# Normalising attention probabilities inside their transposition: diagonal products on TensorE instead of scalings on VectorE

## The chip, the cores and the metric

The kernel runs on one core of a Trainium2 chip. The metric is the device time of one execution in microseconds, the median over the runs shown. All data are float32.

## The reference, cut to what matters

One inference step through two layers for a group of 512 latent tokens (the sample) and one of 128 context tokens (the prompt), model width 1024. The second layer has two attention mixers, grouped-query attention (4 heads) and multi-head latent attention (4 heads). Both call the same block:

```python
def block_attention(q, k, v, scale):
    def one_block(qblk):
        s = jnp.einsum('bqhgd,bkhd->bhgqk', qblk, kf) * scale
        p = jax.nn.softmax(s, axis=-1)
        return jnp.einsum('bhgqk,bkhe->bqhge', p, vf)
```

A sample query reads 640 keys (512 latent and 128 context), a prompt query 128. The result is multiplied by a gate and goes through an output projection, a norm and the residual. The change concerns only how the softmax's division by the row sum meets the product with the values.

## The kernel before, in words

The program is written engine by engine: each engine has its list of instructions in a fixed order, and semaphores connect them. Nothing reorders them. PSUM is used as a ring of 8 banks of 128x512; every filling of a bank has a running number f, TensorE waits until the bank is free (`wait_free`), raises `full` when it has written, and the reader raises `free`. `wait_full` and `wait_drained` wait for these.

The attention stage has ten units in the order of `UNITS`: sample heads 0 to 3, the prompt's heads 0 to 3 together (unit 4), sample heads 4 to 7 (units 5 to 8), the prompt's heads 4 to 7 (unit 9). For a sample unit the 512 queries are four groups g of 128, and each group has a row of 640 keys. Two buffers hold the unnormalised and then normalised probabilities (`prob[u % 2]`, queries on the partitions), two the transposed ones (`probT[u % 2]`, keys on the partitions). All of them are views of the large tile `phase`, under which name the profile lists them.

- TensorE computes scores(0) and scores(1), and then for each unit u: turn_probabilities(u), scores(u + 2), values(u). Behind units 4 and 6 it also spreads gate rows over the partitions (`spread_gates`: 8 products of the all-ones matrix with a 128x128 diagonal matrix, two banks of four). Scores fill 5 banks in a sample unit, a turn 5, values 1; in a prompt unit it is one each. A turn is 4 transposes to a bank, 20 in a sample unit and 4 in a prompt unit (`turn4`, L1229). Every product goes through the helper `mm`, L1108. Behind the last unit stands the output projection.
- VectorE takes the row maxima of the scores (L2163 to L2172), forms the reciprocals of the row sums (L2179, L2182), scales the probabilities of the four groups by them (L2185, one instruction of 128x640 for each), and multiplies the values by the gate (L2193, L2195). It runs maxima(u + 2), normalise(u + 2), gate_output(u).
- ScalarE takes exponentials out of PSUM with their sums (L1078, L1081), and copies the transposed probabilities out of PSUM (L1091, take_probT). It runs exponentials(0) and (1), and then take_probT(u), exponentials(u + 2).

TensorE's turn of unit u waits until VectorE has scaled all four groups (`prob_ready`), and its values until ScalarE has emptied the turn's last bank. ScalarE's exponentials of unit u wait until TensorE has written the last bank of the turn of unit u - 2, since both use the same `prob`.

Of the kernel before, what the change touches and what calls it, by code (L numbers as in the profile page):

```python
# [19 lines left out]
ALU = mybir.AluOpType  # L20
# [3 lines left out]
P = 128  # L24
# [3 lines left out]
NT = (LS + LP) // P  # L28
# [3 lines left out]
H = 4  # L32
# [39 lines left out]
UNITS = [("sample", 0), ("sample", 1), ("sample", 2), ("sample", 3), ("prompt", 0),  # L72
         ("sample", 4), ("sample", 5), ("sample", 6), ("sample", 7), ("prompt", 4)]
# [132 lines left out]
def program(nc, a, out, consts):  # L206

    start = fill_starts(FILLS)
    ctx = ExitStack()
    with ctx:  # L210
# [15 lines left out]
        ident = sb("ident", [P, P])  # L226
# [15 lines left out]
        rsum = sb("rsum", [P, 2, 4])  # L242
# [6 lines left out]
        def view(at, *shape):  # L249
            n = int(np.prod(shape))  # L250
            v = phase[:, at:at + n]
            if len(shape) == 1:
                return v
            names = "abcd"[:len(shape)]
            return v.rearrange(f"p ({' '.join(names)}) -> p {' '.join(names)}",
                               **{k: s for k, s in zip(names, shape)})
# [95 lines left out]
        vm, kpT = hflat[:, 0:3072].rearrange("p (t n) -> p t n", t=NT + 1), hflat[:, 3072:3072 + TOK + P]  # L352
        prob = [view(0, H, 640), view(2560, H, 640)]
        probT = [view(7936, NT, 512), view(10496, NT, 512)]


        GE, BE, CS, EG, NEG, TOT, KDF, GL, T0, T1, T3 = range(11)
# [70 lines left out]
        prob_ready = sem("prob_ready")  # L428
# [7 lines left out]
        units = unit_fills(start["att"])  # L436
        last_tr = [g["levels"][-1] + 3 * len(g["chains"]) - 1 for g in inv_groups]

        def bank(f):
            return ps[:, f % BANKS, :]  # L440

        def wait_full(eng, f):
            eng.wait_ge(bank_full[f % BANKS], f // BANKS + 1)

        def wait_free(eng, f):
            if f >= BANKS:
                eng.wait_ge(bank_free[f % BANKS], f // BANKS)

        def wait_drained(eng, f):
            eng.wait_ge(bank_free[f % BANKS], f // BANKS + 1)  # L450

        def full(f):
            return bank_full[f % BANKS]
# [652 lines left out]
        def _(pe):  # L1106
# [17 lines left out]
            f = start["film"]  # L1124
# [7 lines left out]
            f = start["vectors"]  # L1132
# [7 lines left out]
            for o in range(2):  # L1140
                for t in range(NT):
                    for s in range(2):
                        f = start[f"filt{o}"] + 2 * t + s
# [81 lines left out]
            def turn4(f, src):  # L1225

                wait_free(pe, f)
                for h in range(H):
                    ins = nc.tensor.transpose(bank(f)[:, h * P:h * P + P], src(h), idn)  # L1229
                ins.then_inc(full(f), 1)  # L1230
# [19 lines left out]
            for o in range(2):  # L1250
                f = start[f"fft{o}"]
# [4 lines left out]
                for j in range(8):  # L1256
                    kt, part, odd = j // 4, (j % 4) // 2, j % 2
                    wait_free(pe, f)
                    for k in range(2):
                        ins = mm(bank(f), dft[:, 2 * odd + k, part * 256 + kt * P:part * 256 + kt * P + P],  # L1260
                                 hy_v[:, 2 * odd + k, :], k == 0, k == 1)
# [6 lines left out]
                if o == 0:  # L1268
                    f = start["ab"]
                    pe.wait_ge(ab_in, 48)  # L1270
                    wait_free(pe, f)
                    for t in range(NT):
                        for k in range(KD):
                            ins = mm(bank(f)[:, 16 * t:16 * t + 16], hT[:, k, toks(t)], abw[:, k, :], k == 0, k == KD - 1)
# [3 lines left out]
                f = start[f"fft{o}_back"]  # L1278
# [7 lines left out]
                if o == 0:  # L1286
                    for t in range(TS):
                        wait_free(pe, f)
                        for k in range(4):
                            ins = mm(bank(f), idft[:, k, toks(t)], Y[t // 2][k], k == 0, k == 3)  # L1290
# [4 lines left out]
                    for k in range(2):  # L1295
                        ins = mm(bank(f), idft_p[:, k, :], Yp[k], k == 0, k == 1)
                    ins.then_inc(full(f), 1)
                else:
                    for m in range(4):
                        wait_free(pe, f)  # L1300
                        for odd in range(2):
                            for k in range(4):
                                ins = mm(bank(f)[:, odd:LS:2], Y[odd][k][:, m * P:m * P + P],
                                         idft[:, k, odd * 256:odd * 256 + 256], k == 0, k == 3)
# [4 lines left out]
                    for m in range(4):  # L1309
                        for k in range(2):  # L1310
                            ins = mm(bank(f)[:, m * P:m * P + P], Yp[k][:, m * P:m * P + P], idft_p[:, k, :],
                                     k == 0, k == 1)
# [35 lines left out]
            f = start["cumsum"]  # L1348
# [27 lines left out]
            for g in inv_groups:  # L1376
# [4 lines left out]
                for l, b in enumerate(LEVELS):  # L1381
                    fl = g["levels"][l]
                    for n, (t, d) in enumerate(chains):
# [3 lines left out]
                        for h in range(H):  # L1387
                            ins = mm(bank(fl + n)[:, h * 64:h * 64 + 64], LT[t][:, d, h * P:h * P + P],
                                     Tv[:, h, :, d, :])
                        ins.then_inc(full(fl + n), 1)  # L1390
                    for n, (t, d) in enumerate(chains):
# [4 lines left out]
                        for h in range(H):  # L1396
                            ins = mm(bank(fl + nch + n)[:, h * 64:h * 64 + 64],
                                     Uinv[:, 2 * t + d, h * P:h * P + P], Xl[t][:, d, h * 64:h * 64 + 64])
# [10 lines left out]
            for i, s in enumerate(SCAN):  # L1409
# [3 lines left out]
                for d in range(2):  # L1413
# [7 lines left out]
                    for h in range(H):  # L1421
                        ins = mm(bank(fs + d)[:, h * P:h * P + P], kT[:, h, toks(tt[d])], St[:, d, h * P:h * P + P])
                    ins.then_inc(full(fs + d), 1)
                for d in range(2):
                    wait_free(pe, fs + 2 + d)
                    for h in range(H):
                        ins = mm(bank(fs + 2 + d)[:, h * P:h * P + P], qT[:, h, toks(tt[d])],
                                 St[:, d, h * P:h * P + P])
                    ins.then_inc(full(fs + 2 + d), 1)
                for d in range(2):  # L1430
                    wait_drained(pe, fs + d)
                    wait_free(pe, fs + 4 + d)
                    for h in range(H):
                        ins = mm(bank(fs + 4 + d)[:, h * P:h * P + P], Uinv[:, 2 * tt[d] + d, h * P:h * P + P],
                                 rr[:, d, h * P:h * P + P])
                    ins.then_inc(full(fs + 4 + d), 1)
                for d in range(2):
# [3 lines left out]
                    for h in range(H):  # L1441
                        ins = mm(bank(fs + 6 + d)[:, h * P:h * P + P], kd[:, d, h * P:h * P + P],
                                 vn[:, d, h * P:h * P + P])
                    ins.then_inc(full(fs + 6 + d), 1)
                for d in range(2):
                    wait_free(pe, fs + 8 + d)
                    for h in range(H):
                        ins = mm(bank(fs + 8 + d)[:, h * P:h * P + P], intraT[:, 2 * tt[d] + d, h * P:h * P + P],
                                 vn[:, d, h * P:h * P + P])
# [23 lines left out]
            for j in range(6):  # L1473
# [3 lines left out]
                for t in range(NT):  # L1477
# [3 lines left out]
                    f = start["in_tm"] + NT * j + t  # L1481
                    wait_free(pe, f)
                    for k in range(KD):
                        ins = mm(bank(f)[:, 0:n], hT[:, k, toks(t)], wchunk(i)[:, k, 0:n], k == 0, k == KD - 1)
                    ins.then_inc(full(f), 1)
            for j in range(4):
                f = start["in_g"] + 3 * j
                project_cm(f, chunk_of[f + 2])

            for t in range(NT + 1):  # L1490
                f = start["tr_att"] + 3 * t
# [19 lines left out]
            for h in range(H):  # L1511
                f = start["q_nope"] + h
                wait_free(pe, f)
                for k in range(2):
                    ins = mm(bank(f), qw[:, k, h, 0:P], mqT[:, k, 0:LS], k == 0, k == 1)
                ins.then_inc(full(f), 1)
            f = start["q_nope"] + H
            wait_free(pe, f)
            for h in range(H):
                for k in range(2):  # L1520
                    ins = mm(bank(f)[:, h * P:h * P + P], qw[:, k, h, 0:P], mqT[:, k, LS:TOK], k == 0, k == 1)
            ins.then_inc(full(f), 1)
            for t in range(NT):
                f = start["q_pe"] + t
                wait_free(pe, f)
                for k in range(2):
                    ins = mm(bank(f)[:, 0:WC], mqT[:, k, toks(t)], qw[:, k, :, P:P + ROPE], k == 0, k == 1)
                ins.then_inc(full(f), 1)
            for h in range(H):
                f = start["k_nope"] + h  # L1530
                wait_free(pe, f)
                mm(bank(f), kw[:, h, 0:P], ckvT[:, 0:LS]).then_inc(full(f), 1)
            for g in range(2):
                f = start["k_nope"] + H + g
                wait_free(pe, f)
                for h in range(2):
                    ins = mm(bank(f)[:, h * WC:h * WC + WC], kw[:, 2 * g + h, 0:P], ckvT[:, LS:TOK + P])
                ins.then_inc(full(f), 1)
            for t in range(NT + 1):
                f = start["v_up"] + t  # L1540
                wait_free(pe, f)
                mm(bank(f), ckvT[:, toks(t)], kw[:, :, P:2 * P]).then_inc(full(f), 1)
            for t in range(NT):
                f = start["tr_qpe"] + t
# [5 lines left out]
                for h in range(H):  # L1550
                    ins = nc.tensor.transpose(bank(f)[0:ROPE, h * P:h * P + P], qpe[:, t, h * ROPE:(h + 1) * ROPE], idn)
# [27 lines left out]
            def turn_probabilities(u):  # L1579
                kind, h0 = UNITS[u]  # L1580
                pe.wait_ge(prob_ready, 4 * u + 4)
                f = units[u]["t"]
                n = 5 if kind == "sample" else 1
                for k in range(n):
                    turn4(f + k, lambda g: prob[u % 2][:, g, k * P:k * P + P])

            def values(u):
                kind, h0 = UNITS[u]
# [33 lines left out]
        def _(dve):  # L1622
# [8 lines left out]
            tt, ts, stt = nc.vector.tensor_tensor, nc.vector.tensor_scalar, nc.vector.scalar_tensor_tensor  # L1631
# [14 lines left out]
            for layer in range(2):  # L1646
                for n, (c0, c1) in enumerate(((0, LS), (LS, TOK))):
                    f = start["film"] + 2 * layer + n
# [15 lines left out]
            for o in range(2):  # L1664
                for t in range(NT):
                    f = start[f"filt{o}"] + 2 * t
                    pl = plus[o][:, t, :]
                    for s, taps in enumerate((plus, minus)):
                        wait_full(dve, f + s)
                        ins = tt(taps[o][:, t, :], bank(f + s), window[:, t, :], ALU.mult)  # L1670
# [121 lines left out]
            for n, dst in enumerate((hy_v, hy_x1)):  # L1792
                for t in range(NT):
                    f = start["tr_hy"] + NT * n + t
# [5 lines left out]
            for o in range(2):  # L1800
                f = start[f"fft{o}"]
                if o == 0:
                    wait_full(dve, start["tr_hy"] + 2 * NT - 1)
                for kt in range(2):
# [15 lines left out]
                    ins = tt(q, q, p_sq, ALU.add)  # L1820
                    if kt == 0:
                        chained(ins)
                        tt(q[0:1, 0, :], q[0:1, 0, :], mid_rows[0:1, 0, :], ALU.subtract)
                        ins = tt(q[0:1, 1, :], q[0:1, 1, :], mid_rows[0:1, 1, :], ALU.add)  # L1824
# [17 lines left out]
                if o == 0:  # L1842
                    f = start["ab"]
# [3 lines left out]
                f = start[f"fft{o}_back"]  # L1847
# [52 lines left out]
            f = start["cumsum"]  # L1900
# [128 lines left out]
            for i, s in enumerate(SCAN):  # L2029
# [9 lines left out]
                for d in range(2):  # L2039
                    f = fs + d  # L2040
                    wait_full(dve, f)
                    for h in range(H):
                        ins = stt(rr[:, d, h * P:h * P + P], bank(f)[:, h * P:h * P + P], sc(NEG, d, h),  # L2043
                                  v_tm[:, tl[d], h * P:h * P + P], ALU.mult, ALU.add)
                    ins.then_inc(free(f), 1)
                for d in range(2):
                    f = fs + 2 + d
                    wait_full(dve, f)
                    for h in range(H):
                        oh = o_acc[:, tl[d], h * P:h * P + P]  # L2050
                        ins = stt(oh, bank(f)[:, h * P:h * P + P], sc(EG, d, h), oh, ALU.mult, ALU.add)  # L2051
                    ins.then_inc(free(f), 1)
                    wait_drained(dve, f)
                for d in range(2):
                    f = fs + 4 + d
# [4 lines left out]
                for d in range(2):  # L2060
                    f = fs + 6 + d
# [5 lines left out]
                for d in range(2):  # L2067
                    f = fs + 8 + d
# [14 lines left out]
            for n, t in enumerate(NORM_ORDER):  # L2083
                f = start["tr_o"] + n
# [89 lines left out]
            def normalise(u):  # L2174
                kind, h = UNITS[u]
                f = units[u]["s"]
                if kind == "sample":
                    wait_drained(dve, f)
                    chained(tt(ssum[:, u % 2, 1, :], ssum[:, u % 2, 0, :], ssum[:, u % 2, 1, :], ALU.add))  # L2179
                else:  # L2180
                    wait_drained(dve, f)
                chained(nc.vector.reciprocal(rsum[:, u % 2, :], ssum[:, u % 2, 1, :]))  # L2182
                width = 640 if kind == "sample" else P
                for g in range(4):
                    ts(prob[u % 2][:, g, 0:width], prob[u % 2][:, g, 0:width], rsum[:, u % 2, g:g + 1], None,  # L2185
                       ALU.mult).then_inc(prob_ready, 1)

            def gate_output(u):
                kind, h = UNITS[u]
# [49 lines left out]
```

## Time and profile before

| | |
|---|---|
| median of 3 runs | 1207.32 us |
| lowest and highest | 1203.03 and 1209.61 us |
| the profiled execution | 1207.92 us, its span 1206.1 us |
| mean granted clock of TensorE | 0.951 |
| TensorE busy | 1108.1 us, 92% |
| VectorE busy | 617.3 us, 51% |
| ScalarE busy | 308.3 us, 26% |

The span is from the first to the last instruction of the profiled execution; times in the rows below are counted from its start. PE is TensorE's matmuls, PEld its loads of the stationary operand, DVE VectorE, ACT ScalarE, POOL GpSimd. Matmuls overlap, so the mean of one is longer than the distance between two starts; for a rate, starts are to be compared. The granted clock is 1.0 at 2.4 GHz and 0.5 at 1.2 GHz.

### The profile page before, as it was taken

What the parts mean: (1) busy time and instruction counts of PE and PEld (TensorE: products, weight loads), DVE (VectorE), ACT (ScalarE), POOL (GpSimd) and SP (SyncE); (2) the same over time, 40 slices, a digit from 0 to 9 for tenths busy, and PEclk for the clock granted to TensorE, in tenths of its full rate; (3) what the DMA queues carried; (4) which work ended last, traced back from release to release, by engine and by line L of the source; (5) the groups of instructions that cost most, each with busy time, mean ns of one, the idle gap of its engine ahead of it and who ended that gap; (6) DMA issues with size and microseconds to landing.
All of it is one profiled execution on the core that took longest, in us unless ns stands there. A gap on an engine that the chain in (4) does not pass through costs nothing.

```text
span 1206.1 us, 13374 instructions
## 1 busy us (share of the span) xinstructions
PE 1108.1 (92%) x5234; PEld 795.7 (66%) x5234; DVE 617.3 (51%) x1426; ACT 308.3 (26%) x751; POOL 121.1 (10%) x158
## 2 busy tenths in 40 slices
PE   2999999998899897899898879989999997999997
PEld 1456565666547565669598868868885574656786
DVE  3988326558576779774845950250005524554104
ACT  1063200010011234361121011341125056545112
POOL 2020000000111002230003220250000020010001
PEclk9987999999799898897999989989999999999999
DMA  8456124422001242010004021142121210000012
GB/s 269 136 182 197 41 76 134 140 71 69 1 0 45 70 139 71 2 35 1 1 1 140 2 88 43 63 124 70 61 70 36 70 48 1 1 1 1 1 35 87
DMA packets 68430, 78.99 MB, mean 65 GB/s; under 512 B 2606, under 2 KB 63518, under 8 KB 68368
## 3 DMA queue, kind: packets, MB, share of 16 engines
q1 hardware_dynamic: 64776, 69.54, 18.1%
q0 software_dynamic: 2304, 7.96, 2.1%
q8 instruction: 42, 0.69, 0.2%
q10 hardware_dynamic: 1288, 0.64, 0.2%
q14 instruction: 20, 0.16, 0.0%
HBM read 74.62 MB, written 3.51 MB: 65 GB/s over the span
## 4 chain that ended last, share of the span: by engine, by line
PE 74%; DVE 16%; ACT 4%; POOL 3%; issue 2%; DMA 1%; SPq 0%; POOLq 0%; DVEq 0%; ACTq 0%
PE ps L1108 70%; PE ps L1229 4%; DVE phase L1778 1%; DVE mix L1692 1%; DVE pad L1692 1%; DVE xreg L1778 1%; DVE xreg L2043 1%; DVE phase L2051 1%; POOL stat L605 1%; DVE xreg L2065 1%; ACT phase L1078 1%; DMA phase<-in_hyena_sin_freq 1%; POOL stat L604 0%; DMA wring<-in_mod_w 0%; PE ps L1205 0%
## 5 line engine op out<-in xcount | busy, mean ns | idle before, releaser
L1108 PE MATMUL ps<-hT,wring 128*128 128x512 f32 (+2 forms) x1376 | 363.0, 425 | 2.1 <-ACT hT L809 2.1
L1108 PEld LDWEIGHTS ps<-hT,wring 128*128 128x128 f32 x1376 | 206.4, 192 | 157.5 <-issue 155.1
L1108 PE MATMUL ps<-phase 128*128 128x512 f32 (+4 forms) x518 | 167.4, 468 | 10.3 <-ACT phase L759 5.0
L1108 PE MATMUL ps<-wring,mix 128*128 128x256 f32 x640 | 141.3, 384 | 3.0 <-issue 2.2
L1108 PEld LDWEIGHTS ps<-phase 128*128 128x128 f32 (+2 forms) x518 | 87.6, 197 | 75.6 <-issue 61.1
L1108 PEld LDWEIGHTS ps<-wring,mix 128*128 128x128 f32 x640 | 123.3, 193 | 20.8 <-issue 2.6
L1108 PE MATMUL ps<-wring,hT 128*128 128x256 f32 (+1 forms) x480 | 100.6, 373 | 0.0
L1108 PEld LDWEIGHTS ps<-wring,hT 128*128 128x128 f32 x480 | 89.8, 192 | 10.7
L2091 DVE SCALAR_TENSOR_TENSOR phase<-phase,yst 128x1024 f32<-128x1024 f32 x10 | 12.8, 1284 | 125.6 <-POOL yst L605 125.6
L1229 PE MATMUL ps<-ident,phase 128*128 128x128 f32 x376 | 52.8, 297 | 20.1 <-DVE phase L1979 5.7
L1108 PE MATMUL ps<-xreg,phase 128*128 128x128 f32 (+1 forms) x420 | 57.3, 296 | 11.6 <-DVE xreg L2057 4.9
L1692 DVE SCALAR_TENSOR_TENSOR mix<-wring,scond,mix 128x256 f32<-128x256 f32 x168 | 67.5, 477 | 0.0
L1229 PEld LDWEIGHTS ps<-ident,phase 128*128 128x128 f32 x376 | 47.6, 155 | 26.8 <-issue 9.4
L1108 PE MATMUL ps<-hT,phase 128*128 128x64 f32 (+3 forms) x258 | 64.8, 388 | 0.0
L1108 PEld LDWEIGHTS ps<-xreg,phase 128*128 128x128 f32 x420 | 49.4, 193 | 17.9 <-issue 10.5
L2106 DVE TENSOR_SCALAR ostat<-ostat 128x35 f32<-128x35 f32 x1 | 0.2, 180 | 109.8 <-ACT pad L1003 109.8
L1108 PEld LDWEIGHTS ps<-hT,phase 128*128 128x128 f32 (+1 forms) x258 | 37.2, 196 | 18.0 <-issue 17.9
L968 ACT ACTIVATE phase<-ps 128x256 f32<-128x256 f32 x40 | 15.3, 384 | 123.1 <-PE ps L1108 123.1
L834 ACT ACTIVATE pad<-ps 128x512 f32<-128x512 f32 x24 | 14.1, 599 | 124.2 <-PE ps L1108 114.7
L1692 DVE SCALAR_TENSOR_TENSOR pad<-wring,scond,pad 128x256 f32<-128x256 f32 x112 | 44.9, 471 | 0.0
L1108 PE MATMUL ps<-mix,phase 128*128 128x64 f32 (+1 forms) x136 | 33.5, 416 | 5.3 <-DVE phase L1661 5.3
L617 POOL TENSOR_TENSOR phase<-xreg 128x512 f32<-128x512 f32 x4 | 7.2, 1789 | 265.0 <-DVE xreg L1824 250.8
(304 smaller groups left out, 1263.3 us busy)
## 6 DMA issues: line engine op xcount, KB each, us to landing
wring<-in_mod_w SPq DMA_DIRECT2D x24, 1024.0 KB, 5.2
wring<-in_even_in_w SPq DMA_DIRECT2D x16, 1024.0 KB, 7.2
wring<-in_odd_in_w SPq DMA_DIRECT2D x9, 1024.0 KB, 5.2
wring<-in_even_out_w SPq DMA_DIRECT2D x4, 1024.0 KB, 7.5
wring<-in_odd_out_w SPq DMA_DIRECT2D x4, 1024.0 KB, 5.2
xreg<-in_x_sample SPq DMA_DIRECT2D x1, 2048.0 KB, 13.8
xreg<-in_x_sample POOLq DMA_DIRECT2D x1, 2048.0 KB, 7.9
out_y_sample<-xreg SPq DMA_DIRECT2D x4, 512.0 KB, 2.6
```

The lines of the kernel that those rows point to most:

```text
L605: nc.gpsimd.tensor_tensor(dst, src, eps[:, 2:3].broadcast_to([P, src.shape[1]]), ALU.pow)\
L834: nc.scalar.activation(pad[:, m, 2:2 + LS], bank(f + m), ACT.Copy).then_inc(free(f + m), 1)
L968: nc.scalar.activation(y[:, t, WC * j:WC * j + WC], bank(f)[:, 0:WC], ACT.Copy)\
L1078: nc.scalar.activation(prob[u % 2][:, g, 0:LS], bank(f + 1 + g), ACT.Exp, scale=scale, bias=nmax[:, u % 2, g:g + 1], accum_out=ssum[:, u % ...
L1108: return nc.tensor.matmul(o, l, r, start=first, stop=last)
L1229: ins = nc.tensor.transpose(bank(f)[:, h * P:h * P + P], src(h), idn)
L1692: ins = stt(o, w, sc, o, ALU.mult, ALU.add)
L1778: chained(stt(o, src, w, o, ALU.mult, ALU.add))
L2043: ins = stt(rr[:, d, h * P:h * P + P], bank(f)[:, h * P:h * P + P], sc(NEG, d, h), v_tm[:, tl[d], h * P:h * P + P], ALU.mult, ALU.add)
L2051: ins = stt(oh, bank(f)[:, h * P:h * P + P], sc(EG, d, h), oh, ALU.mult, ALU.add)
L2065: ins = stt(Sh, Sh, sc(GL, d, h), bank(f)[:, h * P:h * P + P], ALU.mult, ALU.add)
L2091: chained(stt(y[:, t, :], y[:, t, :], yst[:, 1, t:t + 1], gb_l[layer][:, 0 if t < TS else 1, :], ALU.mult, ALU.mult))
```

## The change

The four scalings of the probabilities go. In their place VectorE multiplies the identity, for each of the four groups, by the column of reciprocals, which gives a diagonal matrix of 128x128 (`share`, two buffers of four, in the room that the rotary query parts had). TensorE turns a block of unnormalised probabilities by a product with the diagonal matrix as the moving operand, in place of a transpose: the block enters as the stationary operand, so that the product is its transpose with column q multiplied by the reciprocal sum of query q. VectorE waits, ahead of writing `share`, until the turn that read it two units earlier is done, and in the first two units until the rotary query parts that lay there have been read and copied.

```diff
+        share = [view(24320, 4, P), view(24832, 4, P)]
...
                 for k in range(n):
-                    turn4(f + k, lambda g: prob[u % 2][:, g, k * P:k * P + P])
+                    wait_free(pe, f + k)
+                    for g in range(H):
+                        ins = mm(bank(f + k)[:, g * P:g * P + P], prob[u % 2][:, g, k * P:k * P + P], share[u % 2][:, g, :])
+                    ins.then_inc(full(f + k), 1)
...
                 chained(nc.vector.reciprocal(rsum[:, u % 2, :], ssum[:, u % 2, 1, :]))
-                width = 640 if kind == "sample" else P
+                if u >= 2:
+                    wait_full(dve, units[u - 2]["t"] + (4 if UNITS[u - 2][0] == "sample" else 0))
+                else:
+                    wait_drained(dve, start["tr_qpe"] + NT - 1)
                 for g in range(4):
-                    ts(prob[u % 2][:, g, 0:width], prob[u % 2][:, g, 0:width], rsum[:, u % 2, g:g + 1], None,
-                       ALU.mult).then_inc(prob_ready, 1)
+                    ts(share[u % 2][:, g, :], ident[:, :], rsum[:, u % 2, g:g + 1], None, ALU.mult).then_inc(prob_ready, 1)
```

## Rows read from the trace of the kernel before

**Rows 1.** The page: busy time, share of the span, instructions.

```profile
PE 1108.1 (92%) x5234; PEld 795.7 (66%) x5234; DVE 617.3 (51%) x1426; ACT 308.3 (26%) x751; POOL 121.1 (10%) x158
```

**Rows 2.** The page: the chain that ended last, shares by engine.

```profile
PE 74%; DVE 16%; ACT 4%; POOL 3%; issue 2%; DMA 1%; SPq 0%; POOLq 0%; DVEq 0%; ACTq 0%
```

**Rows 3.** The chain in the attention stage: start us, us, engine, line.

```profile
1000.36 2.42 ACT phase L1063 x5
...
1019.33 0.36 ACT phase L1081 x2
...
1021.64 9.46 PE ps L1108 x26
...
1065.17 8.67 PE ps L1108 x32
...
1111.75 6.08 PE ps L1108 x26
```

**Rows 4.** Timeline of TensorE: start, busy us, line, count, idle before and its releaser.

```profile
1013.88 1.53 PE L1229 MATMUL ps<-ident,phase 128*128 128x128 f32 x12 [0.40 <-DVE phase L2185]
1019.74 1.90 PE L1229 MATMUL ps<-ident,phase 128*128 128x128 f32 x8 [4.32 <-ACT phase L1081]
...
1041.74 2.35 PE L1229 MATMUL ps<-ident,phase 128*128 128x128 f32 x20
1043.92 5.68 PE L1108 MATMUL ps<-phase 128*128 128x128 f32 x18
...
1074.55 1.95 PE L1108 MATMUL ps<-phase,ones 128*128 128x128 f32 x16
1076.34 2.35 PE L1229 MATMUL ps<-ident,phase 128*128 128x128 f32 x20
1079.44 0.49 PE L1108 MATMUL ps<-phase 128*128 128x128 f32 x2 [0.75 <-DVE mix L2195]
...
1117.67 2.35 PE L1229 MATMUL ps<-ident,phase 128*128 128x128 f32 x20
1121.00 4.53 PE L1108 MATMUL ps<-phase,hT 128*128 128x512 f32 x10 [0.99 <-ACT phase L1091]
```

**Rows 5.** Timeline of VectorE: the scalings of units 0, 4 and 6.

```profile
1011.89 1.94 DVE L2185 TENSOR_SCALAR phase<-phase,rsum 128x640 f32<-128x640 f32 x4
...
1047.83 0.88 DVE L2185 TENSOR_SCALAR phase<-phase,rsum 128x128 f32<-128x128 f32 x4
...
1076.41 2.37 DVE L2185 TENSOR_SCALAR phase<-phase,rsum 128x640 f32<-128x640 f32 x4
```

**Rows 6.** Timeline of ScalarE: exponentials of unit 8, emptying of unit 8's turn.

```profile
1099.48 0.69 ACT L1078 ACTIVATE phase<-ps,nmax 128x512 f32<-128x512 f32 x1 [3.80 <-DVE nmax L2167]
...
1118.30 2.56 ACT L1091 ACTIVATE phase<-ps 128x512 f32<-128x512 f32 x5 [2.16 <-PE ps L1229]
```

**Rows 7.** Stretches of the start: length, busy of PE, PEld, DVE, ACT, POOL, PEclk, DMA.

```profile
1019.74:1021.43 1.69, 1.69 (x8) 1.69 (x9) 1.62 (x5) 1.69 (x4) 0.00 (x0) 0.53 0.00 0
1021.43:1030.93 9.50, 9.50 (x27) 5.15 (x27) 5.94 (x16) 4.98 (x18) 0.00 (x0) 0.90 0.00 0
...
1033.12:1041.74 8.62, 8.62 (x29) 4.27 (x28) 5.31 (x14) 5.19 (x19) 0.00 (x0) 1.00 0.00 0
```

**Rows 8.** Timeline of TensorE: idle stretches in earlier stages.

```profile
126.00 14.19 PE L1108 MATMUL ps<-hT,wring 128*128 128x512 f32 x34 [2.15 <-ACT hT L809]
...
275.48 5.05 PE L1229 MATMUL ps<-ident,xreg 128*128 128x128 f32 x28 [3.13 <-DVE modc L1703]
...
708.89 0.82 PE L1229 MATMUL ps<-ident,phase 128*128 128x128 f32 x4 [1.21 <-DVE phase L2026]
```

**Rows 9.** Stretches around and behind these; PEclk is the third number from the end.

```profile
126.00:128.00 2.00, 2.00 (x5) 1.03 (x6) 2.00 (x7) 0.00 (x0) 0.00 (x0) 1.00 0.00 0
...
276.00:280.00 4.00, 4.00 (x24) 4.00 (x23) 3.97 (x8) 0.00 (x0) 0.00 (x0) 0.61 0.53 167
...
710.00:714.00 4.00, 1.11 (x4) 0.71 (x4) 3.99 (x6) 0.00 (x0) 0.00 (x0) 0.50 0.03 10
```

## Prediction

> **What bounds the kernel now.** I read the page's busy shares first, then the chain that ended last, then TensorE's timeline through the attention stage, then the clock by stretch, then VectorE and ScalarE there. TensorE is busy 92% of the span, VectorE 51% [rows 1]; the chain runs 74% on TensorE and 16% on VectorE [rows 2]. The shares are averages, so the stage decides. In the chain of the attention stage [rows 3] the reader should see that from 1021.64 to 1073.84 us, and again up to 1117.83, the path lies on TensorE, and that it leaves it in three places: at the start (VectorE scales unit 0's probabilities and takes unit 1's maxima, ScalarE takes exponentials, up to 1019.69), around unit 5 (maxima, exponentials and scaling of unit 6, up to 1079.44), and in the last two units (ScalarE empties banks). TensorE's timeline [rows 4] says the same: the turns of units 1 to 9 begin with no idle time before them (units 2, 5 and 8 stand in the rows). Whatever makes a turn longer there is paid in full; whatever VectorE saves there is worth nothing.
>
> **What is removed.** VectorE's four scalings of 128x640 take 1.94 us a unit [rows 5]; four of 128x128 in the same line, in the prompt units, take 0.88 [rows 5]. The new scaling of the identity has that shape, so it costs 0.88 and saves 1.06 us in each of 8 sample units, nothing in the 2 prompt units. The added waits cost nothing: for units 0 and 1 it is the emptying of the last rotary transposes, which ScalarE ended at 1002.78 [rows 3], 9 us before the first scaling at 1011.89; for later units it is the turn of unit u-2, which TensorE issues ahead of the scores whose maxima VectorE has just read, so nothing is queued behind an open wait. With that order broken, maxima and output gating would queue behind it.
>
> **What is added.** One transpose is one instruction pair on TensorE: 20 in a sample unit, and from the start of the turn at 1041.74 to the next instruction at 1043.92 is 2.18 us, 0.109 us each [rows 4]. A float32 product is two: spread_gates asks for 8 products of 128x128 by 128, and the timeline shows 16 instructions, from 1074.55 to the next start at 1076.34, 1.79 us, 0.224 us a product [rows 4]. Transpose and product alike have a moving operand of 128 columns and a fresh stationary one for each. The new product has the same shape, with probabilities stationary and the diagonal moving. So a turn of 20 grows from 2.18 to 4.48, by 2.30 us; one of 4 by 0.46. The bounds are one transpose's price (nothing added) and two pairs at 0.109 plus the 0.006 by which the rows differ; I take 0.224, from rows of that shape.
>
> **The sum, unit by unit.**
> Units 1, 2, 3, 6, 7: no idle time before or behind the turn, 5 x 2.30 = 11.5.
> Units 4 and 9: 2 x 0.46 = 0.9.
> Unit 5: its turn begins at 1076.34 and would end at 1078.52, but the scores behind it start at 1079.44, waiting for VectorE, which scaled unit 6 (2.37 us) and only then freed a bank with L2195 [rows 4, 5]. With the change TensorE gets there at 1076.34 + 4.48 = 1080.82, and VectorE, with 0.9 to 1.1 of scaling and 0.7 of L2195, has freed the bank by about 1078.2. So 1080.82 - 1079.44 = 1.4: 0.9 of the addition goes into a wait that was there.
> Unit 8: ScalarE empties a bank in some 0.6 us and starts one each 0.51 (5 in 2.56), the values wait for the last [rows 3, 6]. Before, banks came each 0.44 us and ScalarE fell behind: 1117.67 to 1121.00, 3.33. After, they come each 0.90, and only the last emptying is open: 4.48 + 0.17 (the modelled tail of a turn, 2.35 less 2.18) + 0.6 + 0.14 (issue) = 5.4. So 2.1.
> Start, unit 0: VectorE is done 1.06 earlier, so unit 1's maxima and ScalarE's exponentials end at 18.63 instead of 19.69 (all + 1000). TensorE waited 0.40 for the scaling, so its first 12 products start near 1013.4 and end near 1016.1 (12 x 0.224 = 2.7); the other 8 wait for the bank that the last exponentials free, start at 1018.68 and take 1.79. Before, 8 transposes from 1019.74 and the 26 instructions behind them ended at 1030.93, with the clock at its lower level for a part [rows 7]: 1.69 for 8 transposes where 0.87 is usual, and 9.50 where the next unit's same 26 took 8.62. That lost 1.7. If the clock now stays, the same point comes at 1018.68 + 1.79 + 8.62 = 1029.1, 1.8 earlier; if it falls again, 0.1 earlier.
>
> What decides this: TensorE's idle stretch there [rows 4] goes from 4.32 us to about 2.5. In the trace the granted clock fell around an idle stretch of 3.13 us (0.61 in the 4 us behind it) and not around one of 2.15 (1.00) [rows 8, 9]. 2.5 is nearer to the second, so I take no fall: -1.8, with -0.1 as the other end. It also fell, to 0.50, where transposes by fours stood between idle stretches of only 1.2 us [rows 8, 9]. The Trainium skill, "TensorE: Matmul & The Clock Gate", Part 4, says that transposes don't count as the engine being busy for the clock. Those transposes agree with it. By it the 12 products count where the 12 transposes didn't, and the sum is the one without a fall; if they count alike, a fall stays possible.
>
> Sum: 11.5 + 0.9 + 1.4 + 2.1 - 1.8 = +14.1 us. On the profiled execution's 1207.92 (span 1206.1, 1.8 around it) that is 1222.0; the median of the runs shown is 0.6 lower, so 1221.4. The projection behind the stage starts that much later and is otherwise untouched.
>
> **Rivals.**
> *The clock falls again at the start.* All else as above, +15.8: 1223.1. For it: the idle stretch is still longer than one at which the clock held. Against: it is shorter than 3.13, and products stand on both sides of it, not transposes.
> *A product at a transpose's price.* If a product with a diagonal ran as one instruction, nothing is added; the start gains 1.06 (with the later clock as before) and unit 5 gains 0.9: about 1205.4, no measurable change. Against: every product in this trace has two instructions, and the helper is the same line, L1108.
> *VectorE sets the pace.* If each turn waited for VectorE's scaling, the change would give back 8 x 1.06 = 8.5 us, 1198.8, faster. Its place is the head of each turn. It decides only where TensorE has idled there 2.30 us or more. For it: the start and unit 5 do hang on VectorE. Against: at the heads of 7 of 8 sample turns TensorE's idle time is 0, and 0.40 at unit 0 [rows 4].
> *Four instructions for a product.* The turn of 20 takes 4 x 0.112 x 20 = 8.9, 6.8 more than now: 33.9 in five units, 5.9 in unit 5, 6.6 in unit 8, 2.7 in the prompt units, and a start that gains 0.1, +49: 1256. Against: spread_gates' rows. The Trainium skill, "FP8 and Floating Point Precision", TensorE Precision Notes, gives true FP32 four passes through the array; read as four instructions it would give this time, and the trace disagrees, with 16 instructions for 8 products.
> *ScalarE late.* Each turn hands its last bank over 2.3 us later, and ScalarE takes the next exponentials only behind it; if these then came last and half of the 2.3 showed in each of 6 units, +7, 1228. Against: ScalarE waited 3.80 us for the maxima behind the emptying of unit 6 [rows 6]; the longer turn delays those maxima by as much.
>
> **How the numbers follow.** Forecast without the fall 0.48, with the fall 0.38, a transpose's price 0.05, VectorE's pace 0.02, four instructions 0.02, ScalarE late 0.05. The first two are one result with 1.7 between them. Their range adds what single runs of this kernel differ by (1203.03 to 1209.61, about 3.3 to either side, less for a median): 1216 to 1228. That takes in ScalarE late and leaves out the tails. A change below 0.5%, 6 us, can't be told from none here. Faster 0.02; no change 0.06 (a transpose's price and a little of the tail); slower 0.92.
>
> **What would show it.** Turns on L1108 with 40 instructions in about 4.5 us, and none of L1229 left in the stage; VectorE's scalings at 0.22 us each, their idle time before them unchanged; no wait of TensorE for L2195 at unit 5; TensorE idle about 2.5 us in unit 0's turn, with the clock at 1.00 behind it (or at 0.5, the rival); 1121.00's values beginning about 5.4 us after their turn; the projection about 14 us later. The forecast is wrong if a turn shows 20 instructions, or 80, or if TensorE now waits at the head of turns.

## The result, and the profile after

The changed kernel takes 1220.46 us (median of 4 runs, 1218.26 to 1223.11), the kernel before 1205.22 beside it (median of 4). The ratio is 1.0122, with a 95% interval of [1.0101, 1.0144]: 1.2% slower, 15 us. The forecast was 1221.4.

The page's first part and its chain, as in [rows 1, 2]:

```profile
PE 1125.0 (92%) x5402; PEld 814.3 (67%) x5402; DVE 609.3 (50%) x1426; ACT 311.8 (26%) x751; POOL 120.2 (10%) x158
...
PE 75%; DVE 15%; ACT 4%; POOL 3%; issue 2%; DMA 1%; SPq 0%; POOLq 0%; DVEq 0%; ACTq 0%
```

TensorE has 168 instructions more (5402 for 5234), one for each of the 168 products that took the place of a transpose, and 16.9 us more busy time; VectorE has 8.0 us less. The helper's line, L1108 before, is L1109 here.

The chain of the changed kernel in the attention stage, to be read against [rows 3]:

```profile
1009.90 0.67 DVE phase L2192 x3
...
1016.07 0.36 ACT phase L1082 x2
...
1016.48 116.19 PE ps L1109 x598
...
1132.68 0.61 ACT phase L1092
1133.29 0.14 issue
1133.42 5.43 PE ps L1109 x18
...
1141.54 69.35 PE ps L1109 x320
```

Where the chain of before left TensorE around unit 5, it now stays on TensorE for 116 us without a break. TensorE's timeline, against [rows 4]:

```profile
1000.63 7.20 PE L1109 MATMUL ps<-phase 128*128 128x128 f32 x28 [0.91 <-ACT phase L1064]
1009.30 4.66 PE L1109 MATMUL ps<-phase 128*128 128x512 f32 x28 [1.47 <-ACT phase L1082]
1016.48 39.60 PE L1109 MATMUL ps<-phase 128*128 128x128 f32 x208 [2.51 <-ACT phase L1082]
...
1079.08 1.95 PE L1109 MATMUL ps<-phase,ones 128*128 128x128 f32 x16
1080.86 4.85 PE L1109 MATMUL ps<-phase 128*128 128x128 f32 x42
1085.55 0.39 PE L1109 MATMUL ps<-hT,phase 128*128 128x128 f32 x2
...
1098.28 4.85 PE L1109 MATMUL ps<-phase 128*128 128x128 f32 x42
...
1117.47 4.85 PE L1109 MATMUL ps<-phase 128*128 128x128 f32 x42
...
1128.02 4.63 PE L1109 MATMUL ps<-phase 128*128 128x128 f32 x40
1133.42 4.53 PE L1109 MATMUL ps<-phase,hT 128*128 128x512 f32 x10 [0.78 <-ACT phase L1092]
1137.79 1.05 PE L1109 MATMUL ps<-phase 128*128 128x128 f32 x8
...
1141.54 3.72 PE L1109 MATMUL ps<-wring,mix 128*128 128x256 f32 x16 [0.78 <-DVE mix L2201]
```

A turn of a sample unit is 40 instructions. In the row at 1080.86 two more, of the next scores, are merged in; taking them off (0.22), the turn of unit 5 lasts from 1080.86 to 1085.33, 4.47 us, where it was 2.18. The wait for VectorE behind it is gone.

The same view of the kernel before, with the starts that are compared below: the first scores, the turns of units 6, 7 and 9, and the projection.

```profile
1002.82 7.20 PE L1108 MATMUL ps<-phase 128*128 128x128 f32 x28 [0.91 <-ACT phase L1063]
...
1092.49 2.35 PE L1229 MATMUL ps<-ident,phase 128*128 128x128 f32 x20
...
1109.40 2.35 PE L1229 MATMUL ps<-ident,phase 128*128 128x128 f32 x20
...
1125.37 0.60 PE L1229 MATMUL ps<-ident,phase 128*128 128x128 f32 x4
...
1128.66 16.67 PE L1108 MATMUL ps<-wring,mix 128*128 128x256 f32 x76 [0.78 <-DVE mix L2195]
```

The chief measure below is the length of the stage, from the first scores (1002.82 before, 1000.63 after) to the projection (1128.66 and 1141.54): 125.84 before and 140.91 after, +15.07. This leaves out what lies ahead of the stage. The span grew by only 12.9, since the stage began 2.2 us earlier in the profiled execution of the changed kernel. The stretches ahead of it have the same instructions in both kernels, but not the same clock: between 790 and 800 us it was granted 0.66, in the other execution 0.56.

VectorE, against [rows 5]: units 0 and 6, and the gating behind unit 6's scaling.

```profile
1009.69 0.88 DVE L2192 TENSOR_SCALAR phase<-ident,rsum 128x128 f32<-128x128 f32 x4
...
1080.93 1.38 DVE L2192 TENSOR_SCALAR phase<-ident,rsum 128x128 f32<-128x128 f32 x4
1082.23 0.68 DVE L2201 TENSOR_TENSOR mix<-ps,mix 128x512 f32<-128x512 f32 x1
```

The clock at the start, against [rows 7]; the clock is the third number from the end:

```profile
1016.48:1018.70 2.22, 2.22 (x10) 2.22 (x11) 1.19 (x6) 1.52 (x4) 0.00 (x0) 0.50 0.00 0
1018.70:1028.70 10.00, 10.00 (x37) 5.70 (x36) 5.37 (x16) 5.26 (x18) 0.00 (x0) 0.96 0.00 0
```

It had fallen again by the end of an idle stretch of 2.51 us.

### The profile page after: what moved, and what is told of

It is laid out like the page before. It is cut to its first block, busy times and chain, and to the rows that moved or that the text cites. A ratio compares the mean times of both kernels' runs of the same rounds, so it can differ in the third digit from the quotient of the medians.

```text
span 1219.0 us, 13720 instructions
## 1 busy us (share of the span) xinstructions
PE 1125.0 (92%) x5402; PEld 814.3 (67%) x5402; DVE 609.3 (50%) x1426; ACT 311.8 (26%) x751; POOL 120.2 (10%) x158
## 4 chain that ended last, share of the span: by engine, by line
PE 75%; DVE 15%; ACT 4%; POOL 3%; issue 2%; DMA 1%; SPq 0%; POOLq 0%; DVEq 0%; ACTq 0%
PE ps L1109 72%; PE ps L1230 2%; DVE phase L1782 1%; DVE mix L1696 1%; DVE pad L1696 1%; DVE xreg L1782 1%; DVE xreg L2047 1%; DVE phase L2055 1%; POOL stat L606 1%; PE ps L1206 1%; DVE xreg L2069 1%; POOL stat L605 0%; DMA phase<-in_hyena_sin_freq 0%; ACT phase L1079 0%; DVE pad L1971 0%
## 5 line engine op out<-in xcount | busy, mean ns | idle before, releaser
L1109 PE MATMUL ps<-hT,wring 128*128 128x512 f32 (+2 forms) x1376 | 363.2, 425 | 1.9 <-ACT hT L810 1.9
L1109 PEld LDWEIGHTS ps<-hT,wring 128*128 128x128 f32 x1376 | 206.5, 192 | 157.3 <-issue 155.2
L1109 PE MATMUL ps<-phase 128*128 128x128 f32 (+4 forms) x854 | 204.9, 393 | 11.9 <-ACT phase L760 5.0
L1109 PEld LDWEIGHTS ps<-phase 128*128 128x128 f32 (+2 forms) x854 | 126.5, 196 | 81.1 <-issue 63.2
L1109 PE MATMUL ps<-wring,mix 128*128 128x256 f32 x640 | 141.6, 385 | 3.0 <-issue 2.2
L1109 PEld LDWEIGHTS ps<-wring,mix 128*128 128x128 f32 x640 | 123.5, 193 | 20.8 <-issue 2.6
L1109 PE MATMUL ps<-wring,hT 128*128 128x256 f32 (+1 forms) x480 | 99.5, 370 | 0.0
L1109 PEld LDWEIGHTS ps<-wring,hT 128*128 128x128 f32 x480 | 89.0, 190 | 10.3
L1109 PE MATMUL ps<-xreg,phase 128*128 128x128 f32 (+1 forms) x420 | 57.5, 296 | 11.5 <-DVE xreg L2061 4.9
L1109 PE MATMUL ps<-hT,phase 128*128 128x64 f32 (+3 forms) x258 | 64.6, 387 | 0.1
L1109 PEld LDWEIGHTS ps<-xreg,phase 128*128 128x128 f32 x420 | 49.4, 193 | 17.8 <-issue 10.5
L1109 PEld LDWEIGHTS ps<-hT,phase 128*128 128x128 f32 (+1 forms) x258 | 37.2, 196 | 17.9 <-issue 17.8
L969 ACT ACTIVATE phase<-ps 128x256 f32<-128x256 f32 x40 | 15.3, 384 | 123.4 <-PE ps L1109 123.4
L1230 PE MATMUL ps<-ident,phase 128*128 128x128 f32 x208 | 31.7, 311 | 15.5 <-DVE phase L1983 5.7
L835 ACT ACTIVATE pad<-ps 128x512 f32<-128x512 f32 x24 | 14.1, 599 | 124.4 <-PE ps L1109 114.9
L1230 PEld LDWEIGHTS ps<-ident,phase 128*128 128x128 f32 x208 | 28.2, 164 | 17.3 <-issue 6.7
L1109 PE MATMUL ps<-mix,phase 128*128 128x64 f32 (+1 forms) x136 | 33.4, 415 | 5.3 <-DVE phase L1665 5.3
L996 ACT ACTIVATE phase<-ps 128x256 f32<-128x256 f32 (+1 forms) x30 | 11.3, 375 | 86.5 <-PE ps L1109 86.5
```

The lines of the kernel that those rows point to most:

```text
L835: nc.scalar.activation(pad[:, m, 2:2 + LS], bank(f + m), ACT.Copy).then_inc(free(f + m), 1)
L969: nc.scalar.activation(y[:, t, WC * j:WC * j + WC], bank(f)[:, 0:WC], ACT.Copy)\
L1109: return nc.tensor.matmul(o, l, r, start=first, stop=last)
```

## The experiments

In each, "the stage" is the length defined above. It is read from one execution, but the sequence inside repeats: from unit 6's turn to unit 7's it is 16.91 or 16.92 us in each of the float32 kernels here that turn by transposes. So it shows microseconds that the times of whole runs can't, which lie up to 8 us apart for one kernel (1201.59 to 1209.61 for that of before).

**The TensorE half alone.** VectorE scales as before; the turns are products with the identity.

```diff
-                    turn4(f + k, lambda g: prob[u % 2][:, g, k * P:k * P + P])
+                    wait_free(pe, f + k)
+                    for g in range(H):
+                        ins = mm(bank(f + k)[:, g * P:g * P + P], prob[u % 2][:, g, k * P:k * P + P], idn)
+                    ins.then_inc(full(f + k), 1)
```

> The kernel before, with VectorE scaling the probabilities as before, and each turn made of products with the identity instead of transposes: the change's TensorE half alone. Theory (a product is two instructions, paid in full wherever TensorE leads): units 1, 2, 3, 6, 7 +2.30 each, the prompt units +0.46 each, unit 5 +1.4, unit 8 +2.1, unit 0 +0.9 for the 8 products behind the bank: +16.8, about 1222 us, a little slower than the changed kernel, since VectorE's gains at the start are missing. Rival (the loss of the change comes from its VectorE half, from the new waits or the order there): about 1205, as before.

Measured: 1220.21 us, ratio 1.0137 [1.0113, 1.0161]; the stage takes 142.17 (from 998.60 to 1140.77), +16.3. The rival is out: the loss is in the products. TensorE's timeline at unit 0, and the chain from there:

```profile
1015.50 3.64 PE L1108 MATMUL ps<-ident,phase 128*128 128x128 f32 x16 [2.90 <-ACT phase L1081]
```

```profile
1015.50 116.39 PE ps L1108 x598
```

Here too the chain lies on TensorE alone for 116 us, and from there on it has no wait at the head of a turn.

**The VectorE half alone.** The changed kernel with its turns back as transposes.

```diff
-                    wait_free(pe, f + k)
-                    for g in range(H):
-                        ins = mm(bank(f + k)[:, g * P:g * P + P], prob[u % 2][:, g, k * P:k * P + P], share[u % 2][:, g, :])
-                    ins.then_inc(full(f + k), 1)
+                    turn4(f + k, lambda g: prob[u % 2][:, g, k * P:k * P + P])
```

> The changed kernel with its turns back as transposes: VectorE still only forms the diagonals, which nothing reads, so the probabilities stay unnormalised (the division by the row sum is left out). The change's VectorE half alone. Theory: it is worth 1.06 us at the start and 0.9 at unit 5, nothing elsewhere: -2, about 1203 us; 1.7 less still if the clock doesn't fall in unit 0's turn, whose idle stretch stays some 4.3 us, so I expect the fall to stay. Rival (VectorE sets the pace of the units): 8 x 1.06, about 1197.

Measured: 1202.79 us, ratio 0.9985 [0.9967, 1.0003]; the stage takes 123.79 (1000.27 to 1124.06), -2.05, as expected, and the clock fell. Its timeline of TensorE at unit 0, the stretch behind the wait, and its chain at unit 5:

```profile
1010.77 1.47 PE L1230 MATMUL ps<-ident,phase 128*128 128x128 f32 x12
1016.12 1.47 PE L1230 MATMUL ps<-ident,phase 128*128 128x128 f32 x8 [3.88 <-ACT phase L1082]
```

```profile
1016.12:1019.00 2.88, 2.88 (x16) 2.88 (x17) 1.20 (x6) 2.39 (x5) 0.00 (x0) 0.60 0.00 0
```

```profile
1072.90 2.18 PE ps L1230 x20
1075.08 12.97 PE ps L1109 x42
```

The scores behind unit 5's turn follow it at once. VectorE is relieved of 8 x 1.06 = 8.5 us, and the stage gains 2.05: 1.05 up to unit 1's turn and 1.0 at unit 5. The halves nearly add up. Together, +16.3 and -2.05 make 14.3, but they count the 1.0 of unit 5 twice, since the longer turn covers that wait as well and the faster VectorE has nothing left to remove: 15.3, against 15.07 for the whole change. The 0.2 that is left lies at the start: up to unit 1's turn it is +0.89 and -1.05 for the halves and -0.37 for both.

**The start without products.** The kernel before, with VectorE's idle time used.

```diff
-            for u in range(2):
-                maxima(u)
-                normalise(u)
+            maxima(0)
+            maxima(1, range(0, 2))
+            normalise(0)
+            maxima(1, range(2, 4))
+            normalise(1)
```

Here `maxima` takes the groups to work on, and the context keys with group 0.

> The kernel before, with the first half of unit 1's maxima (the 128 context keys and groups 0 and 1) ahead of unit 0's scaling on VectorE, where it sat idle for 3.05 us. Theory (the start hangs on VectorE, then ScalarE): ScalarE goes on with unit 1's exponentials without a pause, and they end some 3.0 us earlier; TensorE's idle stretch in unit 0's turn shrinks from 4.32 to about 1.4 us, so the clock stays up, another 1.7: -4.7, about 1200.5 us. If the clock falls all the same: -3.0. Rival (the start isn't what the stage waits for): no change.

Measured: 1200.64 us, ratio 0.9965 [0.9948, 0.9982]; the stage takes 121.37 (1004.14 to 1125.51), -4.5. TensorE at unit 0 and the clock behind the wait:

```profile
1015.21 1.53 PE L1229 MATMUL ps<-ident,phase 128*128 128x128 f32 x12 [0.41 <-DVE phase L2186]
1018.23 1.09 PE L1229 MATMUL ps<-ident,phase 128*128 128x128 f32 x8 [1.50 <-ACT phase L1081]
```

```profile
1018.23:1027.78 9.55, 9.55 (x34) 5.20 (x35) 7.47 (x19) 6.57 (x21) 0.00 (x0) 1.00 0.00 0
```

The wait went from 4.32 us to 1.50, the clock stayed at 1.00, and the 8 transposes and 26 instructions behind it took 9.55 where they had taken 11.2 [rows 7]. So 2.8 of the 4.5 us come from the shorter wait and 1.6 from the clock. The start does hang on VectorE, but on its order more than on its work.

**The wait filled, in the changed kernel and in that of before.** In three kernels TensorE repeats work of unit 0's third bank: the changed one with 12 more products (the edit shown), that of before with 32 more transposes, and that of before with 16 products by the identity, which are 32 instructions.

```diff
-                    for g in range(H):
+                    for g in list(range(H)) * (4 if u == 0 and k == 2 else 1):
                         ins = mm(bank(f + k)[:, g * P:g * P + P], prob[u % 2][:, g, k * P:k * P + P], share[u % 2][:, g, :])
```

> The changed kernel, with the four products of the third bank of unit 0's turn made four times over, the same values into the same place: 12 more products, 2.7 us of TensorE's time in the 2.5 us for which it waited for a bank. Theory (the clock falls for want of work in that wait): the granted clock stays at 1.00 through the turn, and the unit ends about 1.7 us earlier less 0.2 for what of the repeats hangs over: -1.5 against the changed kernel, 1219. Rival (the clock falls there whatever stands in the wait): no gain, some 0.2 us more than the changed kernel.

> The kernel before, with the four transposes of the third bank of unit 0's turn made nine times over: 32 more transposes, 3.5 us by 0.109 each, in the 4.32 us for which TensorE waited there. Two theories of the fall of the granted clock behind that wait, which the kernel before, the changed one and the two halves of the change all show. A (it falls for want of any instruction): the clock stays at 1.00 and the stage, from the first scores to the projection, takes 1.7 us less than the 125.84 of before, 124.1. B (transposes don't count as work): the clock falls as before and the stage takes 125.8.

> The same with products of the probabilities with the identity in place of the added transposes: 16 products, 32 instructions, 3.6 us. Under A and B alike the clock stays at 1.00 and the stage takes 124.1 us. If it falls here too, the wait isn't what brings it down.

Measured: the changed kernel, filled, takes 1219.79 us, 1.0122 [1.0097, 1.0147] of the kernel before, in whole runs no different from the changed one; its stage takes 139.53 (999.87 to 1139.40), 1.4 less than 140.91. Two stretches of it:

```profile
1008.50:1016.00 7.50, 7.46 (x54) 6.48 (x55) 5.42 (x17) 4.52 (x18) 0.00 (x0) 1.00 0.01 2
1016.00:1020.00 4.00, 4.00 (x28) 3.27 (x28) 2.01 (x7) 2.21 (x5) 0.00 (x0) 1.00 0.00 0
```

The two kernels of before that are filled ran once each, in 1202.40 us with transposes and 1206.56 with products, beside 1204.10 to 1208.70 in 11 runs of before. Single times as these show nothing either way, so only their stages count. Filled with transposes, the stage of before takes 124.18 (998.95 to 1123.13), with products 124.21 (1003.08 to 1127.29). TensorE with transposes, the clock behind them, and TensorE with products:

```profile
1010.94 3.66 PE L1588 MATMUL ps<-ident,phase 128*128 128x128 f32 x32
...
1015.85 1.09 PE L1229 MATMUL ps<-ident,phase 128*128 128x128 f32 x8 [0.82 <-ACT phase L1081]
```

```profile
1015.85:1025.40 9.55, 9.55 (x34) 5.20 (x35) 7.46 (x19) 6.56 (x21) 0.00 (x0) 1.00 0.00 0
```

```profile
1015.08 3.74 PE L1108 MATMUL ps<-ident,phase 128*128 128x128 f32 x32
...
1020.00 1.09 PE L1229 MATMUL ps<-ident,phase 128*128 128x128 f32 x8 [0.75 <-ACT phase L1081]
```

All three keep the clock at 1.00, and all three stages are 1.4 to 1.7 us shorter. So it is the wait that brings the clock down, and filling it with work of no use shortens the stage. For A against B: TensorE ran nothing but transposes for 5.0 us here (44, from 1010.01 to 1015.03), and the clock stayed up, as with products. That speaks against the rule of the Trainium skill, "TensorE: Matmul & The Clock Gate", Part 4, that transposes don't count. It is one execution.

The transposes by fours that the prediction found to agree with this rule [rows 8, 9] don't settle it either. There too TensorE had stood idle, twice for 1.21 us between 705.81 and 708.89, so the fall can be put down to the idle time as well.

**One instruction for a product.** The changed kernel with `prob` and `share` as bfloat16 views.

```diff
-        prob = [view(0, H, 640), view(2560, H, 640)]
+        prob = [view(at, H * 320).bitcast(BF16).rearrange("p (h n) -> p h n", h=H) for at in (0, 2560)]
...
-        share = [view(24320, 4, P), view(24832, 4, P)]
+        share = [view(at, 2 * P).bitcast(BF16).rearrange("p (h n) -> p h n", h=4) for at in (24320, 24832)]
```

> The changed kernel with the unnormalised probabilities and the diagonals rounded to bfloat16; sums and reciprocals stay float32. Theory (the price of the change is the second instruction of a float32 product): a product is one instruction, at 0.109 us or less, so the stage loses at least the 15.8 us that turns cost and is at or below the 123.8 us of transposes with the same VectorE work; down to some 117 if a product takes half of 0.109. Time 1203 or less, faster than the kernel before. Rival (a product costs more than a transpose for another reason, such as fetching the diagonal): the stage stays near 140 us, 1219.

Measured: 1199.40 us, ratio 0.9941 [0.9924, 0.9959]; the stage takes 119.04 (997.57 to 1116.61), 22 us less than with float32 products. TensorE at unit 5 and unit 6:

```profile
1067.23 1.28 PE L1110 MATMUL ps<-phase 128*128 128x128 bf16 x20
1069.33 0.49 PE L1110 MATMUL ps<-phase 128*128 128x128 f32 x2 [0.82 <-DVE mix L2202]
...
1082.38 1.56 PE L1110 MATMUL ps<-phase 128*128 128x128 bf16 x22
1083.77 0.39 PE L1110 MATMUL ps<-hT,phase 128*128 128x128 f32 x2
```

A turn is 20 instructions and lasts from 1082.38 to 1083.55 (the two of the scores taken off), 1.17 us, 0.058 a product. The diagonals, the waits and the order are the same, so the rival is out: the price of the change was the float32 product. That it is the second instruction alone isn't shown, since a bfloat16 instruction also takes about half of a float32 one (0.058 against 0.112). With short turns the wait for VectorE at unit 5 is back. The gain is not like for like: this kernel rounds the probabilities, which the others keep in float32.

**VectorE's order at both places.** The first reordering, and at unit 4 the gating ahead of the scaling.

```diff
                 if u + 2 < len(UNITS):
                     maxima(u + 2)
+                    if u == 4:
+                        gate_output(u)
                     normalise(u + 2)
-                gate_output(u)
+                if u != 4:
+                    gate_output(u)
```

> The kernel before with unit 1's first maxima ahead of unit 0's scaling, and with unit 4's gating ahead of unit 6's scaling on VectorE, whose order made TensorE wait 0.75 us for a bank at unit 5. Theory: VectorE's work is worth something at these two places alone, and reordering gets it without products: the stage takes the 121.4 us of the first reordering less 0.9, 120.5; time about 1199.5, 0.4% to 0.5% below before. Rival (the scores behind unit 5's turn wait for something else behind the bank): 121.4, as with the first reordering alone.

Measured: 1198.77 us, ratio 0.9948 [0.9932, 0.9964]; the stage takes 120.36 (997.80 to 1118.16), as expected. By its median and its stage this is the shortest of the float32 kernels here, 0.5% below the kernel before, with the transposes and the scalings of before. Its chain at unit 5 has no step on VectorE:

```profile
1067.02 2.18 PE ps L1229 x20
1069.20 12.95 PE ps L1108 x42
```

**Both together.** The bfloat16 products with both reorderings.

> The bfloat16 products and both reorderings of VectorE together (probabilities and diagonals rounded to bfloat16). Theory (the two gains are independent: the one is TensorE's price of a turn, the other VectorE's order at two places): the start gains 2.9 from the earlier exponentials of unit 1 and 1.7 from a clock that stays up, unit 5 the 0.8 for which the bfloat16 kernel waited there: the stage goes from 119.0 to 113.6, the time to about 1194. Rival (with short turns ScalarE's emptying of the turns leads, so earlier work waits for it all the same): the stage stays above 117.

Measured: 1192.18 us, ratio 0.9890 [0.9868, 0.9912]; the stage takes 113.50 (1001.41 to 1114.91). The gains are independent: the two reorderings take 5.54 us off the stage here and 5.48 off that of before. The rival's time is out, though part of what it names is there: in the chain ScalarE's emptying stands between two long stretches of TensorE, and again in the last units.

```profile
1014.42 19.32 PE ps L1110 x84
1033.74 0.02 issue
1033.77 2.56 ACT phase L1093 x5
1036.33 0.14 issue
1036.47 60.29 PE ps L1110 x272
```

## Why the prediction was right, point by point

**The time and the change.** That the time came within 1 us of the forecast is in part luck. The forecast was counted from 1207.32, the median of three runs; beside the changed kernel that of before had 1205.22, 2.1 lower. The change itself was forecast as +14.1 and measured 15.2 in whole runs and 15.07 in the stage, so a change 1.1 too small stood on a base 2.1 too high. The range of 1216 to 1228 doesn't follow from its own terms either: 1221.4 less 3.3 and 1223.1 plus 3.3 give 1218 to 1226. The measured time lies in both.

**The price of a product** was read from spread_gates' rows as 0.224 us, and a turn as 4.48. It measured 4.47. The identity products (+16.3) and the bfloat16 ones (22 us less than float32) show that it is this, and nothing about the diagonals or the waits, that costs.

**The units.** From unit 6's turn to unit 7's, and from there to unit 8's, it is 2.28 longer each (predicted 2.30). Unit 5's own interval grew from 16.15 to 17.42, 1.27 (predicted 1.4), with the wait for the gating absorbed as the prediction said. From unit 8's turn to unit 9's it grew by 2.07 (2.1), from unit 9's to the projection by 0.46 (0.46). From the first scores to unit 5's turn it grew from 73.52 to 80.23, 6.7; the terms for units 0 to 4 made 5.6 without and 7.3 with a fall of the clock. With the instructions of the long row at 1016.48 counted off, this 6.7 is -0.37 up to unit 1's turn, 2.27 for unit 1, 2.08 for unit 2, 2.28 for unit 3 and 0.45 for unit 4. Unit 2 fell short because it had a wait behind its turn after all: ScalarE emptied its last bank only at 1044.93, the values began at 1045.07, 0.2 us late, and the longer turn covers that. The row that the prediction read it from, x18 at 1043.92, hides a wait as short as this.

**What VectorE gives back.** Its scaling fell to 0.88 us, and to 1.38 in unit 6, where GpSimd works at the same time (2.91 us from 1081.11), as it did before. The prediction gave it 1.06 at the start and 0.9 at unit 5 and nothing elsewhere; the VectorE half alone measured 1.05 and 1.0.

**The step that failed** is "2.5 is nearer to the second, so I take no fall". The idle stretch was as forecast, 2.51 us, and the clock had fallen by its end; the rival was what happened, in this execution. The decision by distance between two rows had no ground: 3.13 and 2.15 bound the answer and didn't settle it. The start gave -0.37 for a forecast of -1.8, an error of 1.4, and 0.46 too much in the other terms hid a part of it. Had it been taken the other way, the stage's sum would have been +15.8 for a measured +15.07. In the profiled runs the clock fell around idle stretches of 2.51, 2.90, 3.88, 4.32 and 4.52 us at this place and stayed at 1.69, 1.50, 0.82 and 0.75 (2.90 and 4.52 are those of the identity products and of the bfloat16 products, with 0.50 granted in the 2.50 us behind the one and 0.60 in the 3.07 us behind the other). What decides in between isn't settled. Whether it fell in each of the timed runs isn't known, only in those with a profile.

**The rivals.** A product at a transpose's price: out, by the 40 instructions of a turn and its 4.47 us. VectorE's pace: out, by the VectorE half alone (2.05 of 8.5 us). Four instructions: out, by the same count. ScalarE late: out, since behind each emptying that more exponentials follow ScalarE waited for the maxima, 1.36 to 4.01 us, and the chain has no step on ScalarE from 1016.48 to 1132.66.

## What to carry to other kernels

Before moving arithmetic into a product, look in the trace for how many instructions a product of that type makes and how long they take, beside the transpose: here a float32 product took 0.224 us, a transpose 0.109 and a bfloat16 product 0.058. Work taken from an engine that is off the path is worth what the few places where it leads are worth (2.05 of 8.5 us), and at those places a change of order may give more than a cut in the work (4.5 us, 1.6 of them by the clock, and 5.5 with the second place). Where a short wait of TensorE sits in a stage that it bounds, its price can be more than its length: here 1.6 us of lower clock came on top (11.2 against 9.55).

## What the runs showed of the hardware that was not expected

A bfloat16 product of 128x128 by 128 took 0.058 us and a float32 one 0.224, 3.8 times as much, though it is only two instructions. So the rule of the Trainium skill, "FP8 and Floating Point Precision", TensorE Precision Notes, of four passes for true FP32, is near the time (3.8) and not the count of instructions (two for one). A float32 transpose, at 0.109, lies at half the float32 product and twice the bfloat16 one.

Work of no use made the kernel's stage shorter, in one execution: 32 repeated transposes, 3.5 us of TensorE's time in a wait of 4.32, took 1.66 us off the stage, by keeping the granted clock at 1.00 (2.4 GHz) where it had fallen to 0.5 (1.2 GHz).
